# Gate and up products of a feed-forward step: both blocks' 512-column products ahead of both blocks' 256-column ones

## The chip, the cores and the metric

The kernel runs on one core of one Trainium2 chip. The metric is the device time of one execution in microseconds. Three runs of the kernel before gave 1592.47, 1592.77 and 1592.86 us, median 1592.77 us.

## The reference

Two transformer stacks follow each other on a sequence of 256 tokens of width 1024. The first has one layer (dilated attention, a bidirectional recurrence, and an expert-choice mixture of 16 experts). The second has two layers, and each layer is: feed-forward, mixer (differential attention, short convolution, linear recurrence), feed-forward. The change touches only the feed-forwards of the second stack, of which there are four:

```
D_MODEL = 1024; SEQ = 256; D_FF = 2816; DEPTH_2 = 2
def swiglu(x, w_gate, w_up, w_down):
    return (jax.nn.silu(x @ w_gate) * (x @ w_up)) @ w_down
# each layer: x = x + 0.5 * swiglu(rms_norm_2(x, norm), gate, up, down), mixer, and the same again
```

Everything is float32. The kernel keeps that precision by splitting each operand in a high and a low part and adding three products: high x high, high x low, low x high.

## The kernel before, in words

One program holds a stream for each engine. In the second stack, L is the layer (0, 1) and f the feed-forward in it (0, 1). `ffn(L, f, ...)` on TensorE (L1038) walks the 2816 features in 11 steps (`STEPS`) of 256 (`FS`). A step has a gate product and an up product (`weigh`, L1041), and each has two blocks `n` of 128 features. A block accumulates in a PSUM bank of its own, `bank(2 * r + n)`: gate in banks 0 and 1, up in banks 2 and 3. A block takes eight `long` products (L1049: high weights as the stationary operand, high and low tokens side by side, 512 columns), one for each 128 rows of the 1024 inputs, and eight `short` ones (L1053: low weights, high tokens, 256 columns), which add on the first 256 columns of the same bank. The last product of a `weigh` counts up `used[j]` (L1073), for which ScalarE waits before it copies half of the result out (`low`, L1511).

There are two branches. The first gate product of an `ffn` gets `fresh`: its tokens are only just being written, so it takes the long products of both blocks in an order written out by hand, then the shorts of both blocks. All the others take, for n = 0 and then for n = 1, eight longs and eight shorts.

`down` (L1085, products at L663 to L665, all 512 columns) multiplies the hidden block of the step before with the down weights. The order on TensorE is: gate(0) fresh, up(0), `rstd_rows`, gate(1), up(1), down(0), gate(2), up(2), down(1), and so on; up(s) is followed by down(s-1), and down by gate(s+1).

`rstd_rows` (L1075, four 128-column products at L1082) writes the reciprocal norms of the tokens as rows in bank 1, the bank of gate block n = 1. ScalarE copies them out twice (L1523, L1524), and the second copy counts up `r_done`. In its own order ScalarE comes to these copies only after `low(UP)` of step 0 (L1511) and after rounding the next up weights to their high part (L1501). TensorE's gate product therefore waits for `r_done` (L1068 to L1069) just before the longs of n = 1. The wait is in every gate product, but from the third step on its count has been reached long before.

Weights: SyncE loads 1 MB pieces in three buffers, ScalarE makes the high part (L1501), VectorE the low part (L2061), and TensorE waits for both before the first product on a piece (L1033).

Of the kernel before, what the change touches and what calls it, by code (L numbers as in the profile page):

```python
# [138 lines left out]
def two_blocks(nc, x_in, w_in, w_out, wg, wu, wd, relb, f1g, f1u, f1d, w_in2, w_out2, f2g, f2u, f2d,  # L139
               const, band, onehot, future, one, prm_in, fin_w, out):  # L140
    with ExitStack() as ctx:
# [47 lines left out]
        def bank(b, n=1):  # L189
            return ps[:, b * BANK:(b + n) * BANK]  # L190
# [165 lines left out]
        def by_cols(w):  # L356
            return w.rearrange("p (k n) -> p k n", k=KD)
# [48 lines left out]
        def buf(f, r):  # L406
            return RUNS["ffn", f, r][0]
# [4 lines left out]
        def nth(L, f, r, s):  # L412

            return PIECES[buf(f, r)] * L + RUNS["ffn", f, r][1] + s

        def nth_last(L, f):
            return PIECES[f] * L + RUNS["last", f][1]
# [161 lines left out]
        def _(pe):  # L579
# [76 lines left out]
            def rows3(left, w, tiles, last, blocks=range(2)):  # L656

                (w_h, w_l), (left_h, left_l) = [by_rows(p) for p in w], left
                for k in blocks:
                    for t in tiles:  # L660
                        for n in range(2):
                            to, ts, ns = bank(4 + 2 * t + n), slice(t * P, t * P + P), slice(512 * n, 512 * n + 512)
                            pe.matmul(to, left_h[:, k, ts], w_h[:, k, ns], start=False, stop=False, skip_group_check=True)  # L663
                            pe.matmul(to, left_h[:, k, ts], w_l[:, k, ns], start=False, stop=False, skip_group_check=True)  # L664
                            mm = pe.matmul(to, left_l[:, k, ts], w_h[:, k, ns], start=False, stop=last and k == 1,  # L665
                                           skip_group_check=True)
                return mm


            def last_rows3(left, w, done):  # L670

                (w_h, w_l), (left_h, left_l), t = [by_rows(p) for p in w], left, TT - 1
                for n in range(2):
                    for k in range(2):
                        to, ts, ns = bank(4 + 2 * t + n), slice(t * P, t * P + P), slice(512 * n, 512 * n + 512)
                        pe.matmul(to, left_h[:, k, ts], w_h[:, k, ns], start=False, stop=False, skip_group_check=True)
                        pe.matmul(to, left_h[:, k, ts], w_l[:, k, ns], start=False, stop=False, skip_group_check=True)
                        mm = pe.matmul(to, left_l[:, k, ts], w_h[:, k, ns], start=False, stop=k == 1, skip_group_check=True)
                    mm.then_inc(done if n else sem["part_ps"], 1)
# [352 lines left out]
            def parts(j, n):  # L1032
                pe.wait_ge(raw_free[j], n + 2)  # L1033
                return wh[j], wl[j]
# [3 lines left out]
            def ffn(L, f, fresh, done):  # L1038
                q = STEPS * (2 * L + f)

                def weigh(s, r, fresh=None):  # L1041

                    j = buf(f, r)
                    w_h, w_l = [by_cols(p) for p in parts(j, nth(L, f, r, s))]
                    if fresh is None and not (r == UP and isinstance(s, int)):
                        pe.wait_ge(sem["added"], 2 * q + 2 * s - 1 + r)

                    def long(n, k):
                        pe.matmul(bank(2 * r + n).rearrange("p (m s) -> p m s", m=2), w_h[:, k, n * P:n * P + P], xT_hl[:, :, k, :],  # L1049
                                  start=k == 0, stop=False, skip_group_check=True)  # L1050

                    def short(n, k):
                        return pe.matmul(bank(2 * r + n)[:, 0:S], w_l[:, k, n * P:n * P + P], xTh[:, k, :], start=False,  # L1053
                                         stop=k == KD - 1, skip_group_check=True)

                    if fresh is not None:
                        for n, k in ((0, 0), (0, 1), (0, 2), (0, 3), (1, 0), (1, 1), (1, 2), (1, 3), (0, 4), (1, 4), (0, 5), (1, 5),
                                     (0, 6), (1, 6), (0, 7), (1, 7)):
                            if n == 0 and k % 2 == 0:
                                pe.wait_ge(sem["xT_lo"], fresh + k // 2 + 1)  # L1060
                            long(n, k)
                        for n in range(2):
                            for k in range(KD):
                                mm = short(n, k)
                    else:
                        for n in range(2):
                            if r == GATE and n == 1:
                                pe.wait_ge(sem["r_done"], 2 * L + f + 1)  # L1068
                            for k in range(KD):  # L1069
                                long(n, k)  # L1070
                            for k in range(KD):
                                mm = short(n, k)
                    mm.then_inc(used[j], 1)  # L1073

                def rstd_rows():  # L1075

                    pe.wait_ge(sem["masks_zero"], 4)
                    pe.wait_ge(sem["diag_act"], 3 * L + 2 * f + 2)
                    pe.wait_ge(sem["diag_dve"], 3 * L + 2 * f + 2)
                    pe.wait_ge(sem["added"], 2 * q + 1)  # L1080
                    for t in range(TT):
                        mm = pe.matmul(bank(1)[:, t * P:t * P + P], ones_p, diag[:, t, :], start=True, stop=True)  # L1082
                    mm.then_inc(sem["r_ps"], 1)

                def down(c, s, done=None):  # L1085
                    j, n = (buf(f, DOWN), nth(L, f, DOWN, s)) if done is None else (f, nth_last(L, f))
                    w = parts(j, n)
                    pe.wait_ge(sem["hid_done"], STEPS * (2 * L + f) + s + 1)
                    if done is None:
                        rows3((hidh[c], hidl[c]), w, range(TT), False).then_inc(used[j], 1)  # L1090
                    else:
                        rows3((hidh[c], hidl[c]), w, [0], True).then_inc(sem["half_done"], 1)
                        last_rows3((hidh[c], hidl[c]), w, done)

                weigh(0, GATE, fresh)
                weigh(0, UP)
                rstd_rows()
                with pe.Fori(0, STEPS // 2) as i:
                    weigh(2 * i + 1, GATE)
                    weigh(2 * i + 1, UP)  # L1100
                    down(0, 2 * i)
                    weigh(2 * i + 2, GATE)
                    weigh(2 * i + 2, UP)
                    down(1, 2 * i + 1)
                down(0, STEPS - 1, done)
# [1290 lines left out]
```

## Time and profile before

| What | Value |
|---|---|
| median of three runs | 1592.77 us |
| span of the profiled execution (first to last instruction) | 1591.9 us |
| TensorE matmul busy | 1427.9 us (90%) |
| VectorE busy | 851.2 us (53%) |
| ScalarE busy | 740.4 us (47%) |
| long products (L1049) | 1408, 353.0 us busy |
| short products (L1053) | 1408, 195.7 us busy |
| feed-forwards and mixers of the second stack | from about 634 us to the end |

The profile gives the profiled execution by its span, 1591.9 us; the median time is 0.9 us longer, which lies outside the first and the last instruction. Matmuls are pipelined: a matmul's own duration overlaps the next one's. What a stretch of matmuls costs is read from the distance of its start from the start of what follows, not from its busy time.

### The profile page before, as it was taken

The numbers are of one execution on the slowest core, as the hardware profiler recorded it, in microseconds if no ns is written. First come the engines' busy times: TensorE is split into PE (matmuls) and PEld (weight loads), VectorE is DVE, ScalarE is ACT, GpSimd is POOL, SyncE is SP. The second block draws the span as 40 slices with busy tenths as digits, with TensorE's granted clock in tenths as the row PEclk, the third lists the DMA queues.
The fourth block names the chain that finished last, engine by engine and source line by source line (L and its number), as shares of the span: only waits on it lengthen the run. The fifth ranks groups of instructions, "written<-read, shape, count | busy, mean of one in ns | idle before, by whom it ended". The sixth has DMA issues, their size and how long they took to land.

```text
span 1591.9 us, 23396 instructions
## 1 busy us (share of the span) xinstructions
PE 1427.9 (90%) x9300; PEld 1080.4 (68%) x9300; DVE 851.2 (53%) x1165; ACT 740.4 (47%) x876; POOL 31.3 (2%) x32
## 2 busy tenths in 40 slices
PE   7999888567666657999999999999999999999998
PEld 7998522111111112888889888888888889888887
DVE  4677522121121112866666876666866666876665
ACT  5564332221222223755565664444755565664444
POOL 0032000000000000000000000000000000000000
PEclk9999999988888999999999999999999999999999
DMA  7654999999999999665555356553665545356662
GB/s 238 197 177 167 423 404 427 428 427 427 427 427 427 427 427 372 220 208 186 184 159 185 106 190 198 192 186 117 228 202 193 184 155 190 106 184 197 193 192 79
DMA packets 164245, 400.39 MB, mean 252 GB/s; under 512 B 5784, under 2 KB 136264, under 8 KB 151752
## 3 DMA queue, kind: packets, MB, share of 16 engines
q1 hardware_dynamic: 164152, 399.30, 68.2%
q8 instruction: 54, 0.88, 0.2%
q14 instruction: 23, 0.19, 0.0%
q10 hardware_dynamic: 16, 0.01, 0.0%
HBM read 398.23 MB, written 1.06 MB: 251 GB/s over the span
## 4 chain that ended last, share of the span: by engine, by line
PE 72%; DMA 22%; DVE 3%; issue 1%; ACT 1%; another core or an unknown queue 1%; SPq 0%; DVEq 0%; ACTq 0%
PE ps L1049 20%; PE ps L1053 11%; PE ps L663 6%; PE ps L664 6%; PE ps L665 6%; DMA ring<-w_expert_down 6%; PE ps L943 3%; DMA work<-w_expert_up 3%; DMA work<-w_expert_gate 3%; DMA ring<-w_expert_gate 3%; DMA ring<-w_expert_up 3%; DMA work<-w_expert_down 3%; PE ps L638 3%; PE ps L639 3%; PE ps L640 3%
## 5 line engine op out<-in xcount | busy, mean ns | idle before, releaser
L2061 DVE TENSOR_TENSOR wl_sb<-raw_sb,wh_sb 128x2048 fp32r<-128x2048 f32 x162 | 370.9, 2292 | 167.9 <-ACT wh_sb L1501 167.8
L1049 PE MATMUL ps<-xT_both,wh_sb 128*128 128x512 f32 x1408 | 353.0, 393 | 4.9 <-DVE xT_both L1713 4.7
L1501 ACT ACTIVATE wh_sb<-raw_sb 128x2048 fp32r<-128x2048 f32 x162 | 309.1, 1909 | 51.1 <-PE ps L640 48.6
L1049 PEld LDWEIGHTS ps<-xT_both,wh_sb 128*128 128x128 f32 x1408 | 255.3, 189 | 54.9 <-DVE xT_both L1713 7.6
L1053 PEld LDWEIGHTS ps<-xT_both,wl_sb 128*128 128x128 f32 x1408 | 191.5, 190 | 13.5
L1053 PE MATMUL ps<-xT_both,wl_sb 128*128 128x256 f32 x1408 | 195.7, 282 | 0.0
L943 PE MATMUL ps<-ring,work 128*32 128x512 f32 x832 | 111.6, 664 | 58.9 <-DMA ring<-w_expert_up 26.9
L1511 ACT ACTIVATE xT_sb<-ps 128x512 f32<-128x512 f32 x88 | 52.5, 596 | 210.0 <-PE ps L1053 210.0
L663 PE MATMUL ps<-wh_sb,hidh_sb 128*128 128x512 f32 x368 | 144.3, 392 | 0.7 <-DVE wl_sb L2061 0.7
L664 PE MATMUL ps<-wl_sb,hidh_sb 128*128 128x512 f32 x368 | 143.7, 390 | 0.0
L2033 DVE COPY work<-ps 128x512 f32<-128x512 f32 x32 | 32.8, 1075 | 207.0 <-PE ps L943 207.0
L665 PE MATMUL ps<-wh_sb,hidl_sb 128*128 128x512 f32 x368 | 143.2, 389 | 0.0
L943 PE MATMUL ps<-work 128*32 128x512 f32 x576 | 84.6, 715 | 43.5 <-DMA work<-w_expert_up 24.9
L943 PEld LDWEIGHTS ps<-ring,work 128*32 128x32 f32 x832 | 25.3, 116 | 131.8 <-issue 67.0
L943 PEld LDWEIGHTS ps<-work 128*32 128x32 f32 x576 | 18.6, 122 | 97.0 <-issue 50.6
L638 PE MATMUL ps<-xT_both,wh_sb 128*128 128x256 f32 x288 | 83.1, 288 | 0.0
L639 PE MATMUL ps<-xT_both,wh_sb 128*128 128x256 f32 x288 | 81.5, 283 | 0.0
L640 PE MATMUL ps<-xT_both,wl_sb 128*128 128x256 f32 x288 | 81.4, 283 | 0.0
L663 PEld LDWEIGHTS ps<-wh_sb,hidh_sb 128*128 128x128 f32 x368 | 69.2, 188 | 15.3 <-DVE wl_sb L2061 1.5
L665 PEld LDWEIGHTS ps<-wh_sb,hidl_sb 128*128 128x128 f32 x368 | 69.1, 188 | 14.8
L664 PEld LDWEIGHTS ps<-wl_sb,hidh_sb 128*128 128x128 f32 x368 | 69.3, 188 | 12.7
L1526 ACT ACTIVATE work<-work 128x512 f32<-128x512 f32 x44 | 28.0, 636 | 106.9 <-DVE work L2085 106.9
(333 smaller groups left out, 2028.5 us busy)
## 6 DMA issues: line engine op xcount, KB each, us to landing
raw_sb<-ffn_gate SPq DMA_DIRECT2D x44, 1024.0 KB, 5.3
raw_sb<-ffn_up SPq DMA_DIRECT2D x44, 1024.0 KB, 5.3
raw_sb<-ffn_down SPq DMA_DIRECT2D x44, 1024.0 KB, 4.9
ring<-w_expert_gate SPq DMA_DIRECT2D x20, 2048.0 KB, 47.8
ring<-w_expert_up SPq DMA_DIRECT2D x16, 2048.0 KB, 49.6
ring<-w_expert_down SPq DMA_DIRECT2D x16, 2048.0 KB, 49.6
work<-w_expert_up SPq DMA_DIRECT2D x13, 2048.0 KB, 48.3
work<-w_expert_down SPq DMA_DIRECT2D x13, 2048.0 KB, 49.0
```

Of the source, the lines that this page charges most:

```text
L638: pe.matmul(to, w_h[:, k, fs], x_h[:, k, :], start=k == 0, stop=False)
L639: pe.matmul(to, w_h[:, k, fs], x_l[:, k, :], start=False, stop=False)
L640: mm = pe.matmul(to, w_l[:, k, fs], x_h[:, k, :], start=False, stop=k == KD - 1)
L663: pe.matmul(to, left_h[:, k, ts], w_h[:, k, ns], start=False, stop=False, skip_group_check=True)
L664: pe.matmul(to, left_h[:, k, ts], w_l[:, k, ns], start=False, stop=False, skip_group_check=True)
L665: mm = pe.matmul(to, left_l[:, k, ts], w_h[:, k, ns], start=False, stop=last and k == 1, skip_group_check=True)
L943: mm = pe.matmul(bank(b + n)[j * CAP:j * CAP + CAP, :], stationary[:, Q4 * h + j, :], w[:, j, 512 * n:512 * n + 512], start=h == 0, stop=h ...
L1049: pe.matmul(bank(2 * r + n).rearrange("p (m s) -> p m s", m=2), w_h[:, k, n * P:n * P + P], xT_hl[:, :, k, :], start=k == 0, stop=False, s ...
L1053: return pe.matmul(bank(2 * r + n)[:, 0:S], w_l[:, k, n * P:n * P + P], xTh[:, k, :], start=False, stop=k == KD - 1, skip_group_check=True)
L1501: nc.scalar.activation(wh[j], raw[j], ACT.Copy).then_inc(sem["w_hi"], 1)
L1511: nc.scalar.activation(f_low[r], split(r)[:, :, 1, :], ACT.Copy).then_inc(sem["low_done"], 1)
L2061: dve.tensor_tensor(wl[j], raw[j], wh[j].bitcast(F32), ALU.subtract).then_inc(raw_free[j], 1)
```

## The change

The loop over the two blocks is cut in two in the second branch: the longs of both blocks come first, then the shorts of both. The wait for `r_done` stays just before the longs of n = 1.

```
                     else:
                         for n in range(2):
                             if r == GATE and n == 1:
                                 pe.wait_ge(sem["r_done"], 2 * L + f + 1)
                             for k in range(KD):
                                 long(n, k)
+                        for n in range(2):
                             for k in range(KD):
                                 mm = short(n, k)
                     mm.then_inc(used[j], 1)
```

## Rows read from the trace of the kernel before

**Rows 1.** Head of the page, and its first section: busy us (share) xinstructions.

```profile
span 1591.9 us, 23396 instructions
...
PE 1427.9 (90%) x9300; PEld 1080.4 (68%) x9300; DVE 851.2 (53%) x1165; ACT 740.4 (47%) x876; POOL 31.3 (2%) x32
```

**Rows 2.** Costliest groups: line, engine, tiles, xcount | busy us, mean ns | idle before.

```profile
L1049 PE MATMUL ps<-xT_both,wh_sb 128*128 128x512 f32 x1408 | 353.0, 393 | 4.9 <-DVE xT_both L1713 4.7
...
L1053 PE MATMUL ps<-xT_both,wl_sb 128*128 128x256 f32 x1408 | 195.7, 282 | 0.0
```

**Rows 3.** TensorE's waits from 617 to 1592 us, the longest: total, times, longest.

```profile
PE ps L1049 <- DVE xT_both L1713: 4.7, 4, 1.2
```

**Rows 4.** Chain of waits, 661 to 680 us: start us, us, what.

```profile
662.86 1.81 PE ps L1049 x8
664.67 0.95 PE ps L1053 x8
665.63 1.84 PE ps L1049 x8
```

**Rows 5.** Timeline of TensorE, first gate and up of ffn(0, 0): start us, us.

```profile
633.95 4.27 PE L1049 MATMUL ps<-xT_both,wh_sb 128*128 128x512 f32 x16 [1.19 <-DVE xT_both L1713]
638.06 2.08 PE L1053 MATMUL ps<-xT_both,wl_sb 128*128 128x256 f32 x16
639.97 2.00 PE L1049 MATMUL ps<-xT_both,wh_sb 128*128 128x512 f32 x8
641.81 1.11 PE L1053 MATMUL ps<-xT_both,wl_sb 128*128 128x256 f32 x8
```

**Rows 6.** Timeline of TensorE, gate(1) of ffn(0, 0), behind `rstd_rows`.

```profile
645.92 2.10 PE L1049 MATMUL ps<-xT_both,wh_sb 128*128 128x512 f32 x8
647.86 1.11 PE L1053 MATMUL ps<-xT_both,wl_sb 128*128 128x256 f32 x8
648.81 2.04 PE L1049 MATMUL ps<-xT_both,wh_sb 128*128 128x512 f32 x8
650.69 1.11 PE L1053 MATMUL ps<-xT_both,wl_sb 128*128 128x256 f32 x8
```

**Rows 7.** Timeline of the weight loads: n = 1 longs of gate(1), all four feed-forwards.

```profile
648.75 1.68 PEld L1049 LDWEIGHTS ps<-xT_both,wh_sb 128*128 128x128 f32 x8
...
939.37 1.68 PEld L1049 LDWEIGHTS ps<-xT_both,wh_sb 128*128 128x128 f32 x8
...
1127.03 1.69 PEld L1049 LDWEIGHTS ps<-xT_both,wh_sb 128*128 128x128 f32 x8
...
1417.64 1.69 PEld L1049 LDWEIGHTS ps<-xT_both,wh_sb 128*128 128x128 f32 x8
```

**Rows 8.** Timeline of ScalarE, up to the second copy, all four feed-forwards.

```profile
645.76 0.60 ACT L1511 ACTIVATE xT_sb<-ps 128x512 f32<-128x512 f32 x1 [2.67 <-PE ps L1053]
646.25 1.91 ACT L1501 ACTIVATE wh_sb<-raw_sb 128x2048 fp32r<-128x2048 f32 x1
...
648.32 0.39 ACT L1524 ACTIVATE xT_sb<-ps 128x256 f32<-128x256 f32 x1
...
938.93 0.39 ACT L1524 ACTIVATE xT_sb<-ps 128x256 f32<-128x256 f32 x1
...
1126.59 0.39 ACT L1524 ACTIVATE xT_sb<-ps 128x256 f32<-128x256 f32 x1
...
1417.20 0.39 ACT L1524 ACTIVATE xT_sb<-ps 128x256 f32<-128x256 f32 x1
```

**Rows 9.** Timeline of VectorE: low part of the hidden block, before down(0).

```profile
655.80 0.69 DVE L2093 TENSOR_TENSOR hidl_sb<-work,hidh_sb 128x512 fp32r<-128x512 f32 x1
```

**Rows 10.** Timeline of TensorE in a mixer: 256-column products alone, for 30 us.

```profile
842.07 0.28 PE L640 MATMUL ps<-xT_both,wl_sb 128*128 128x256 f32 x1
842.19 0.28 PE L638 MATMUL ps<-xT_both,wh_sb 128*128 128x256 f32 x1
```

**Rows 11.** Windows view: us, busy us (x) by engine, PEclk, DMA share, GB/s.

```profile
616.70:1589.50 972.80, 961.65 (x5546) 833.80 (x5538) 652.37 (x797) 535.87 (x617) 2.35 (x7) 1.00 0.55 179
```

More of the change, by code:

```diff
@@ L1070, in weigh @@
                                 long(n, k)
+                        for n in range(2):
                             for k in range(KD):
```

## The prediction

> **What bounds the kernel now.** I read the page's head and busy times first. TensorE is busy for 1427.9 of 1591.9 us, no other engine for more than 851.2 us [rows 1]. The changed products are the 1408 longs and 1408 shorts [rows 2]. Of these, 1408 / 16 = 88 `weigh` calls: 11 steps, gate and up, four feed-forwards.
>
> Next, TensorE's waits in the second stack. The longest entry in 975 us is 4.7 us in four waits, the start of each feed-forward [rows 3]. TensorE hardly waits there, so what it saves or loses moves the end one for one. The granted clock over the stretch is 1.00, the 2.4 GHz level [rows 11].
>
> Then the chain of waits through a step, since busy times of matmuls overlap. Eight longs behind a `down` (longs behind longs) take 1.81 us; eight shorts 0.95 us; eight longs behind shorts 1.84 us [rows 4]. So there is a small toll when 512-column products follow 256-column ones: 0.03 us in a run of eight. All later steps repeat this.
>
> Last, the one semaphore wait that stands between the two blocks. It is not in the waits view, but the timelines show it: ScalarE's second copy of the norms ends at 648.32 + 0.39 = 648.71 us [rows 8], and the weight load of the n = 1 longs starts at 648.75 [rows 7]. The other three feed-forwards have the same 0.05 us: 939.32 and 939.37, 1126.98 and 1127.03, 1417.59 and 1417.64 [rows 7, 8]. In gate(1) TensorE thus already waits for `r_done`, and only just: its run of eight longs takes 650.69 - 648.81 = 1.88 us against 1.84 us, so the wait costs it about 0.04 us now [rows 4, 6]. The eight shorts of n = 0, issued from 647.86 to 648.81 us, are what covers it [rows 6].
>
> **The change part by part.** No instruction is added or removed. Order changes within 84 of the 88 calls (the four fresh ones have the new order already).
>
> *Calls without a real wait: 84 less the four gate(1) = 80.* Each loses one passage from shorts to longs in its middle. The n = 1 longs then follow longs: 1.84 becomes 1.81, a gain of 0.03 us (by rounding 0.02 to 0.04). The shorts stand as one run of 16. The fresh calls show that run: 639.97 - 638.06 = 1.91 us against two runs at 0.95 us, a loss of 0.01 (0 to 0.02) [rows 4, 5]. And the toll of the next product behind 16 shorts is not larger than behind eight: 641.81 - 639.97 = 1.84 us [rows 5]. Net 0.03 - 0.01 = 0.02 us a call, 80 x 0.02 = 1.6 us gained. The ends are 0 and 0.04 us a call, so 0 to 3.2 us; I take the middle, because unrounded starts in the trace give 1.841 and 1.8135 us for the two long runs and 1.912 us against 2 x 0.9525 us for the shorts, which is 0.0275 - 0.007 = 0.020.
>
> *The four gate(1) calls.* The wait keeps its place before the n = 1 longs, but the eight shorts that covered it are moved behind them. The chain that ends in `r_done` doesn't depend on them: up(0) ends, `low(UP)` starts at 645.76, L1501 at 646.25 for 1.91 us, the two copies, 648.71 [rows 8]. The first call of the kernel to end earlier is up(0), by 0.02 us, and this is in the 80. So `r_done` stays at 648.7 us, TensorE is through with the n = 0 longs at 647.86 and stands for 648.75 - 647.86 = 0.9 us. The n = 1 longs run when they run now, until 650.69 [rows 6]. Behind them come 16 shorts, 1.91 us, where eight took 0.95: up(1) begins 0.96 us later. Queued behind the waiting product is all of TensorE's stream. Four times 0.96 = 3.84 us lost. Against it, nothing: the toll of the n = 1 longs was already paid as waiting.
>
> Bounds of that. Downwards: ScalarE would have to come to its copies sooner, and its wait before L1511 ended on the last short of up(0) [rows 8], so at best by the 0.02 us already counted; I put 0.90 us as the low end, from the length of the stand itself. Upwards: after the stand the stream has to start again. The eight longs just behind `rstd_rows` took 647.86 - 645.92 = 1.94 us against 1.88 us behind the present wait [rows 6]; 0.06 us more gives 1.02 us. So 3.6 to 4.1 us for the four, value 3.84.
>
> *What could absorb the 0.96 us.* Only a later wait of TensorE on work that doesn't itself hang on TensorE. Down(0) is next; its hidden block is ready at 655.80 + 0.69 = 656.49 us [rows 9], and TensorE comes to it at 657.23 us now, at 658.2 us then. It didn't wait and won't, so there is nothing to take up. The waits at the next feed-forward's start [rows 3] are on norms of results that TensorE has just made; they move along.
>
> *DMA and the other engines.* SyncE's loads wait for VectorE's low parts, not for a place within a `weigh`; `used` is counted up at the last product in either order. Their cover, TensorE's length of step, shrinks by 0.04 us in a step. ScalarE and VectorE are idle for a third and more of the stretch [rows 11], so I cost this at nothing.
>
> Sum: -1.6 + 3.84 = +2.24 us. Against the profiled execution: span 1591.9 + 2.2 = 1594.1 us. The median is 0.9 us above that span, which the change doesn't touch: 1592.77 + 2.24 = 1595.0 us, +0.14%.
>
> A rule is to be weighed against the run of 16 shorts. In the mixer, 256-column products alone start every 0.12 us (842.07, 842.19) with no drift in 30 us [rows 10]. The Trainium skill, "TensorE: Matmul & The Clock Gate", section "Wait — 56ns, not 53.3ns?", says that with hardware decode off the sequencer spends about 62 ns on each MATMUL. If a weight load cost the same, a pair would take 124 ns by an estimate from that page, and a long run of shorts would fall to that pace. No row shows such a pace, and by the row the run costs nothing more. The rival that the rule gives is the third below.
>
> **The rivals.**
>
> First, the wait stays covered. Then only the gain is left: 1592.77 - 84 x 0.02 = 1591.1 us, no measurable change. For it speaks that no wait on `r_done` is in the waits view [rows 3]. Against it stand four pairs of rows 0.05 us apart [rows 7, 8]. It would need `r_done` 0.9 us earlier.
>
> Second, on the slower side: the stand comes and the regrouping gives nothing. The toll of 0.03 us would then belong not to the passage but to each new run on another bank, which is left as it is. Decision point: the n = 1 longs following longs still take 1.84 us. Price 3.84 to 4.1 us, 1596.6 to 1596.9 us, slower by over 0.2%. For it: every 1.84 us run in the trace both follows shorts and begins another bank. Against it: `down` begins another bank at each third or sixth product, and gate runs behind it also change bank, at 1.81 us [rows 4].
>
> Third, long runs of shorts are slower. The two decimals of [rows 10] leave room for 0.125 us in place of 0.12. If each of the eight further shorts in a run cost 0.005 us more, that is 8 x 0.005 x 84 = 3.4 us at the most; at half of it, 1.7 us on top of the sum, the time is 1596.7 us. Against it: 16 shorts in 1.91 us in the fresh call [rows 5]. The 62 ns of the page would give, by estimate, 8 x 4 ns x 84 = 2.7 us.
>
> A fall of the granted clock during the stand I hold unlikely: TensorE idles 1.19 us at 633.95 us [rows 5] in a stretch whose clock is 1.00 [rows 11].
>
> **How the numbers follow.** This kernel's runs differ by 0.4 us, so about 0.2%, 3.2 us, is what can be told from no change. The forecast, 1595.0 us, has 0.81; its own range is 1594.0 (gain 0.035 us a call, stand 0.93 us) to 1596.0. The covered wait has 0.04, the useless regrouping 0.08, the sequencer 0.03, something not seen here 0.04 (split between faster and slower, a little more slower). Same: 0.81 + 0.04, less 0.02 for the forecast's upper edge = 0.83. Slower (above 1595.96): 0.08 + 0.03 + 0.02 + 0.02 = 0.15. Faster (below 1589.6): 0.02. The range is 1593.4 to 1596.8: down to a gain of 0.04 us a call, up to the second rival's end.
>
> **What would show it.** In the changed profile: ScalarE's L1524 as releaser of L1049, four times about 0.7 to 0.9 us; the distance from the first long to the first short of a gate call without wait 3.63 us and of an up call 3.65 us; 16 shorts in 1.91 us; every middle step 0.04 us shorter. It is wrong if steps shorten by more than 0.08 us or not at all, or if up(1) doesn't begin about 0.94 us later than the 651.64 us of now.

## The result, and the profile after

The changed kernel takes 1595.25 us (median of 21 runs, 1593.57 to 1597.78), the kernel before 1592.86 us in the runs beside it (median of 21). The ratio is 1.0014, with a 95% interval of 1.0008 to 1.0020. The kernel became slower by 0.14%. The interval leaves out 1, but the change is less than the 0.2% that the prediction took as the least that can be told from no change.

The 0.9 us between the median time before and the span of its profiled execution are not, as was taken, the time outside the first and the last instruction. Where both numbers of one execution are there, the time is about 1.8 us above the span (1595.69 and 1593.9 us for the changed kernel). So, by an estimate from that, the profiled execution of the kernel before took 1591.9 + 1.8 = 1593.7 us, 0.9 us more than the median one. The predicted difference doesn't depend on it.

The profile says more than the times do. Ahead of the second stack, the mixture of experts ends a little earlier or later in each execution (the first long product of the feed-forwards starts between 631.1 and 633.9 us in the profiles of this study). So for each kernel I take the stretch from the start of the first long product to the start of the last product of the last feed-forward (L678). It stands in the view of a source line: duration ns min/median/max, then first and last start in us. Before:

```profile
L1049 PE MATMUL ps<-xT_both,wh_sb x1408: 387/389/506, 633.9 to 1574.5; 128*128 128x512 f32 x176
...
L678 PE MATMUL ps<-wh_sb,hidl_sb x16: 388/389/389, 815.4 to 1586.3; 128*128 128x512 f32 x16
```

After:

```profile
L1049 PE MATMUL ps<-xT_both,wh_sb x1408: 387/389/506, 633.6 to 1575.4; 128*128 128x512 f32 x176
...
L678 PE MATMUL ps<-wh_sb,hidl_sb x16: 388/389/389, 815.6 to 1588.3; 128*128 128x512 f32 x16
```

The stretch went from 952.4 to 954.7 us: +2.3 us. Lines after L1070 are one further down in the changed kernel. And this profile reaches the second stack 0.38 us sooner (633.57 us, where [rows 5] have 633.95), so 0.38 us is added to the changed one's start times before the two profiles are compared.

TensorE's waits of the changed kernel from 617 us on, where [rows 3] had one long entry, show a second one, ScalarE's second copy of the norms:

```profile
PE ps L1049 <- DVE xT_both L1714: 4.7, 4, 1.2
PE ps L1049 <- ACT xT_sb L1525: 2.9, 4, 0.7
```

The timeline of TensorE around gate(1) of the first feed-forward (start us, us), against [rows 5, 6]:

```profile
639.58 3.82 PE L1049 MATMUL ps<-xT_both,wh_sb 128*128 128x512 f32 x16
643.23 2.08 PE L1053 MATMUL ps<-xT_both,wl_sb 128*128 128x256 f32 x16
645.15 0.61 PE L1083 MATMUL ps<-diag_sb,xT_sb 128*128 128x128 f32 x4
645.51 2.10 PE L1049 MATMUL ps<-xT_both,wh_sb 128*128 128x512 f32 x8
648.35 2.12 PE L1049 MATMUL ps<-xT_both,wh_sb 128*128 128x512 f32 x8 [0.73 <-ACT xT_sb L1525]
650.30 2.07 PE L1053 MATMUL ps<-xT_both,wl_sb 128*128 128x256 f32 x16
652.21 3.82 PE L1049 MATMUL ps<-xT_both,wh_sb 128*128 128x512 f32 x16
```

The first half of gate(1) runs straight into the wait, and TensorE idles there (such an idle time in front of a wait is called a stand here). The shorts that stood there come behind the second half as one run of 16. Up(1) begins 652.21 - 633.57 = 18.64 us after the first long product, where it began 651.64 - 633.95 = 17.69 us after it: 0.95 us later. The stand itself is the predicted 0.9 us: eight longs behind `rstd_rows` take 1.94 us, so the first half is through at 645.51 + 1.94 = 647.45 us, and the second begins at 648.35. The waits view says 0.73 us because it counts from the modelled end of the last long product, which overlaps the next one's place. ScalarE's timeline shows that its chain is where it was, against [rows 8]: with the 0.38 us added, each start lies within 0.04 us of the old one. The weight load of the second half follows 0.05 us behind the end of the last copy, as in [rows 7]:

```profile
645.35 0.60 ACT L1512 ACTIVATE xT_sb<-ps 128x512 f32<-128x512 f32 x1 [2.64 <-PE ps L1053]
645.84 1.91 ACT L1502 ACTIVATE wh_sb<-raw_sb 128x2048 fp32r<-128x2048 f32 x1
647.64 0.37 ACT L1524 ACTIVATE xT_sb<-ps 128x256 f32<-128x256 f32 x1
647.90 0.39 ACT L1525 ACTIVATE xT_sb<-ps 128x256 f32<-128x256 f32 x1
...
648.34 0.76 PEld L1049 LDWEIGHTS ps<-xT_both,wh_sb 128*128 128x128 f32 x4 [1.17 <-ACT xT_sb L1525]
```

The chain of waits now leaves TensorE there, where that of the kernel before stayed on it without a break (start us, us, what):

```profile
645.84 1.91 ACT wh_sb L1502
647.75 0.27 ACT xT_sb L1524
648.02 0.28 ACT xT_sb L1525
...
648.35 2.12 PE ps L1049 x8
650.46 1.91 PE ps L1053 x16
652.38 3.65 PE ps L1049 x16
...
663.41 3.63 PE ps L1049 x16
```

Its last rows show the small gain: 16 longs behind a `down` take 3.63 us and behind shorts 3.65, where two runs of eight took 1.81 or 1.84, and 1.84 [rows 4]. In the 3.63 us the second eight begin another bank and pay nothing for it, which already speaks against the second rival, that the toll belongs to the bank. The granted clock is unchanged, 1.00 from 616.7 to 1592.5 us.

### The profile page after: what moved, and what is told of

Its sections match the earlier page's. It is cut to its first block, busy times and chain, and to the rows that moved or that the text cites. A ratio compares the mean times of both kernels' runs of the same rounds, so it can differ in the third digit from the quotient of the medians.

```text
span 1593.9 us, 23396 instructions
## 1 busy us (share of the span) xinstructions
PE 1430.5 (90%) x9300; PEld 1082.2 (68%) x9300; DVE 851.8 (53%) x1165; ACT 740.5 (46%) x876; POOL 31.3 (2%) x32
## 4 chain that ended last, share of the span: by engine, by line
PE 70%; DMA 23%; DVE 3%; ACT 2%; issue 2%; another core or an unknown queue 0%; SPq 0%; DVEq 0%; ACTq 0%
PE ps L1049 20%; PE ps L1053 11%; PE ps L663 6%; PE ps L664 6%; PE ps L665 6%; DMA ring<-w_expert_down 6%; PE ps L943 3%; DMA ring<-w_expert_up 3%; DMA ring<-w_expert_gate 3%; DMA work<-w_expert_up 3%; DMA work<-w_expert_down 3%; DMA work<-w_expert_gate 3%; PE ps L638 3%; PE ps L640 3%; PE ps L639 3%
## 5 line engine op out<-in xcount | busy, mean ns | idle before, releaser
L1049 PE MATMUL ps<-xT_both,wh_sb 128*128 128x512 f32 x1408 | 338.0, 391 | 7.9 <-DVE xT_both L1714 4.7
L1049 PEld LDWEIGHTS ps<-xT_both,wh_sb 128*128 128x128 f32 x1408 | 260.3, 188 | 63.9 <-DVE xT_both L1714 7.6
L1053 PEld LDWEIGHTS ps<-xT_both,wl_sb 128*128 128x128 f32 x1408 | 180.5, 191 | 6.9
L1053 PE MATMUL ps<-xT_both,wl_sb 128*128 128x256 f32 x1408 | 182.6, 283 | 0.0
L943 PE MATMUL ps<-ring,work 128*32 128x512 f32 x832 | 115.9, 687 | 56.8 <-DMA ring<-w_expert_up 26.5
L943 PE MATMUL ps<-work 128*32 128x512 f32 x576 | 81.2, 690 | 40.7 <-DMA work<-w_expert_up 24.5
L640 PE MATMUL ps<-xT_both,wl_sb 128*128 128x256 f32 x288 | 81.4, 283 | 0.0
```

What stands on the lines that cost most here:

```text
L640: mm = pe.matmul(to, w_l[:, k, fs], x_h[:, k, :], start=False, stop=k == KD - 1)
L943: mm = pe.matmul(bank(b + n)[j * CAP:j * CAP + CAP, :], stationary[:, Q4 * h + j, :], w[:, j, 512 * n:512 * n + 512], start=h == 0, stop=h ...
```

## The experiments

Twelve kernels beside the changed one and the one before. "Second stack" is the stretch above. All ratios are to the kernel before, run on the same chip beside each; its medians there were 1592.70 to 1593.08 us.

| Kernel | median us | ratio (95%) | second stack us | gate(1), us |
|---|---|---|---|---|
| before | 1592.86 | | 952.4 | 5.72 to 5.74 |
| changed | 1595.25 | 1.0014 (1.0008 to 1.0020) | 954.7 | 6.69 to 6.70 |
| odd_gates_as_before | 1590.85 | 0.9990 (0.9981 to 0.9999) | 951.4 | 5.69 to 5.73 |
| half_cover | 1593.86 | 1.0009 (1.0000 to 1.0019) | 953.4 | 6.21 to 6.22 |
| copies_first_new_order | 1591.10 | 0.9991 (0.9982 to 1.0000) | 950.6 | 5.67 |
| copies_first_old_order | 1591.88 | 0.9995 (0.9986 to 1.0004) | 952.5 | 5.67 to 5.69 |
| wait_ahead_of_all_longs | 1604.24 | 1.0072 (1.0058 to 1.0086) | 969.6 | 7.03 to 8.52 |
| wait_ahead_copies_first | 1594.93 | 1.0014 (1.0005 to 1.0023) | 954.8 | 5.64 to 5.67 |
| up_only | 1593.10 | 0.9998 (0.9989 to 1.0007) | 951.5 | 5.73 |
| runs_of_four | 1595.46 | 1.0019 (1.0010 to 1.0029) | 955.2 | 5.73 to 5.74 |
| runs_of_two | 1591.77 | 0.9993 (0.9983 to 1.0002) | 951.3 | 5.68 to 5.72 |
| alternating | 1599.24 | 1.0036 (1.0022 to 1.0050) | 959.5 | 5.72 to 5.75 |
| step_regrouped | 1597.46 | 1.0026 (1.0016 to 1.0037) | 958.5 | 5.67 to 5.69 |
| step_regrouped_not_last | 1589.67 | 0.9977 (0.9968 to 0.9986) | 950.2 | 5.67 to 5.69 |

Gate(1) is counted from its first product to the first product behind it; in the two kernels with the wait ahead the stand lies before that and is not in it. Where a kernel's times and its stretch disagree by a few tenths, the stretch is the finer measure. It too comes from one execution each: what lies outside the feed-forwards' products differs by up to 0.3 us from profile to profile.

### Is the loss in gate(1) alone?

**odd_gates_as_before**

```
-                        for n in range(2):
...
+                            if not apart:
+                                for k in range(KD):
+                                    mm = short(n, k)
+                        if apart:
...
-                    weigh(2 * i + 1, GATE)
+                    weigh(2 * i + 1, GATE, apart=False)
```

> The changed kernel, but the gate products of odd steps (1, 3, 5, 7, 9), gate(1) among them, keep the order of the kernel before. Stand theory (the loss is the eight shorts that no longer cover the wait for r_done in gate(1), 0.96 us in each of four feed-forwards, and all else is a gain of 0.02 us a call): gate(1) takes the 5.72 to 5.74 us of the kernel before, 64 calls keep the gain, so 1.3 us faster than the kernel before and 3.5 us faster than the changed one: about 1591.6 us. Rival (the loss is spread over all regrouped calls, for example because long runs of shorts or the new order itself slow the stream): 64 of 84 calls are still regrouped, so about three quarters of the loss of 2.4 us stays, 1594.6 us.

Measured: 1590.85 us, second stack 951.4 us, 1.0 us less than before and 3.3 us less than changed. The rival's 1594.6 us is out, since 64 of the 84 regrouped calls are still there and no loss is. Of the 1.3 us expected, 0.3 are missing; the calls themselves show 1.3 us, so the rest lies outside them. No wait on the copies is in the waits view, and gate(1) stands in its old form:

```profile
643.17 2.11 PE L1049 MATMUL ps<-xT_both,wh_sb 128*128 128x512 f32 x8
645.12 1.11 PE L1053 MATMUL ps<-xT_both,wl_sb 128*128 128x256 f32 x8
646.07 2.00 PE L1049 MATMUL ps<-xT_both,wh_sb 128*128 128x512 f32 x8
```

**half_cover**

```
                             if r == GATE and n == 1:
+                                for k in range(KD // 2):
+                                    mm = short(0, k)
                                 pe.wait_ge(sem["r_done"], 2 * L + f + 1)
...
-                            for k in range(KD):
+                            for k in range(KD // 2 if r == GATE and n == 0 else 0, KD):
                                 mm = short(n, k)
```

> The changed kernel, but in gate products four of the eight shorts of n = 0 stay ahead of the wait for r_done and the longs of n = 1. Stand theory: the loss falls in proportion to what covers the wait, so gate(1) takes 6.70 - 4 x 0.12 = 6.22 us, half way between the 5.73 us of the kernel before and the 6.70 us of the changed one; 4 x 0.48 = 1.9 us less than the changed kernel, and the 36 other gate products are as long as before (5.56 us): 1594 us. Rival (a stand of any length has a fixed price, or the order within gate(1) matters): gate(1) at 6.7 us or at 5.73 us.

Measured: gate(1) 6.21 to 6.22 us, the other gate products 5.56 us, second stack 953.4 us. Four shorts give back 0.48 us each time, and the stand shrinks to 0.27 us:

```profile
645.94 0.63 PE L1053 MATMUL ps<-xT_both,wl_sb 128*128 128x256 f32 x4
646.84 2.11 PE L1049 MATMUL ps<-xT_both,wh_sb 128*128 128x512 f32 x8 [0.27 <-ACT xT_sb L1527]
```

So the stand has no fixed price; each short ahead of the wait is worth its 0.12 us.

### Is it ScalarE's chain that decides?

**copies_first_new_order** and **copies_first_old_order** (the same edit on either kernel)

```
-                    if not last:
-                        hi(buf(f, UP), nth(L, f, UP, s + 1))
                     if first:
                         act.wait_ge(sem["r_ps"], 2 * L + f + 1)
...
+                    if not last:
+                        hi(buf(f, UP), nth(L, f, UP, s + 1))
```

> The changed kernel, and in step 0 of each feed-forward ScalarE makes its two copies of the norms (and so r_done) ahead of rounding the next up weights (1.91 us) instead of behind it. Stand theory: r_done comes some 1.8 us earlier, at about 646.9 us where the n = 0 longs end at 647.9 us, no stand is left, also not the 0.05 us that the kernel before had: 84 x 0.02 + 4 x 0.05 = 1.9 us faster than before, 1590.9 us. Rival (the wait moves elsewhere): the up weights are rounded 0.65 us later, the hidden block of step 0 is ready at about 657.1 us when TensorE comes to down(0) at about 657.1 us; if that or up(1)'s low part is late by more than a little, TensorE stands there, in the extreme 0.65 us four times, 1593.5 us.

> The kernel before with the same move of ScalarE's two copies. Stand theory: it takes away only the 0.05 us that gate(1) loses on r_done now, four times 0.05 = 0.2 us: 1592.6 us, no measurable change; the regrouping is then worth 1.7 us between this and copies_first_new_order. Rival (the two copies or the later rounding matter by themselves): a change of more than 0.5 us either way.

Measured: with the new order 1591.1 us and 950.6 us, 4.1 us below the changed kernel and 1.7 us below the one before; with the old order 952.5 us, no change: gate(1) did get shorter, by 0.23 us over the four as expected, but up(0) of one feed-forward took 0.12 us longer. In the chain of waits of copies_first_new_order, TensorE goes through gate(1) without a break, and through to down(0), where the rival had put a new wait:

```profile
645.36 0.45 PE ps L1083 x4
645.80 3.67 PE ps L1049 x16
649.48 1.91 PE ps L1053 x16
651.39 3.65 PE ps L1049 x16
655.04 1.91 PE ps L1053 x16
656.96 0.28 PE ps L663
```

The first product of down(0) takes 0.28 us instead of 0.23, so in it the later hidden block costs 0.05 us at most. Between the two kernels with copies first the regrouping is worth 1.9 us.

**wait_ahead_of_all_longs**

```
+                        if r == GATE:
+                            pe.wait_ge(sem["r_done"], 2 * L + f + 1)
                         for n in range(2):
-                            if r == GATE and n == 1:
-                                pe.wait_ge(sem["r_done"], 2 * L + f + 1)
```

> The changed kernel with the wait for r_done ahead of all 16 longs instead of between the eight longs of n = 0 and of n = 1. Stand theory: nothing covers ScalarE's chain any more, the eight longs of n = 0 (1.81 us) come behind the wait too: 4 x 1.81 = 7.2 us more than the changed kernel, 1602.5 us, and gate(1) takes about 8.5 us. Rival (the wait isn't what costs; its time is given back later, or the loss is in the order of the products): within 1 us of the changed kernel.

Measured: 1604.24 us, 9.0 us more than the changed kernel instead of 7.2; in the profiled execution 14.9 us more. TensorE's waits on the copies sum to 10.5 us against 2.9, so the stands grew by 7.6 us, about as worked out:

```profile
PE ps L1049 <- ACT xT_sb L1525: 10.5, 4, 2.7
```

But something came on top. The 16 longs took 5.4 us (647.69 to 653.06), where copies_first_new_order has 3.67:

```profile
644.50 0.61 PE L1083 MATMUL ps<-diag_sb,xT_sb 128*128 128x128 f32 x4
647.69 5.53 PE L1049 MATMUL ps<-xT_both,wh_sb 128*128 128x512 f32 x16 [2.59 <-ACT xT_sb L1525]
653.06 2.07 PE L1053 MATMUL ps<-xT_both,wl_sb 128*128 128x256 f32 x16
```

The windows view of the four places shows why (us, busy us by engine, then PEclk, DMA share, GB/s). The granted clock fell to 0.50, which is 1.2 GHz of 2.4, at every one of the four stands: in two feed-forwards 0.3 and 0.7 us after TensorE had gone on, in the other two while it still stood (it went on at 942.43 and 1133.79 us):

```profile
942.00:945.40 3.40, 2.97 (x7) 2.43 (x8) 3.27 (x3) 2.27 (x5) 0.00 (x0) 0.50 0.60 190
1133.10:1139.90 6.80, 6.11 (x14) 4.84 (x15) 5.48 (x5) 4.87 (x7) 0.00 (x0) 0.50 0.79 257
1430.10:1433.50 3.40, 3.40 (x10) 2.62 (x9) 3.16 (x4) 2.29 (x3) 0.00 (x0) 0.50 0.44 124
648.40:651.80 3.40, 3.40 (x10) 2.63 (x9) 2.91 (x4) 2.29 (x3) 0.00 (x0) 0.50 0.67 198
```

TensorE had products in 15.9 of these 17 us, which at half clock is 7.9 us of time lost by an estimate; the 14.9 us less the 7.6 of the stands leave 7.3. Neither theory had this: the stand is confirmed, the size fails.

That is the profiled execution, 1609.78 us. The other four took 1602.66, 1603.93, 1604.24 and 1604.67 us. The changed kernel's median and the 7.6 us of the stands make 1602.85 us, so they have at most 1.8 us on top, where gate(1) in the profile was longer by 1.4 to 2.9 us in each feed-forward. By these times they have room for about one such fall each and not for four, though the order of the instructions, and with it the stands, is the same.

**wait_ahead_copies_first** (the same with ScalarE's copies ahead)

> wait_ahead_of_all_longs with ScalarE's two copies ahead of rounding the up weights. Stand theory: r_done comes 1.8 us earlier, the stand shrinks from 2.7 to about 1.0 us; gate(1) 6.65 us, the granted clock stays 1.00 through the feed-forwards: 1594.7 us. Rival (any wait ahead of all longs costs the clock, whatever its length): again stretches at half clock and over 1600 us.

Measured: 1594.93 us, 954.8 us; the clock stays 1.00 in all four feed-forwards, with stands of 0.79 to 0.88 us:

```profile
645.72 3.92 PE L1049 MATMUL ps<-xT_both,wh_sb 128*128 128x512 f32 x16 [0.79 <-ACT xT_sb L1523]
```

So a wait in this place doesn't by itself take the clock. In the profiled executions stands of 0.7 to 0.9 us left it at 1.00, and four of 2.6 to 2.7 us came with its fall. The length alone doesn't decide, since by their times the other four executions of wait_ahead_of_all_longs mostly kept the clock through the same stands; what else does isn't shown. The two kernels also ran on different chips.

### What is the small toll?

**up_only**

```
...
+                            if r == GATE:
+                                for k in range(KD):
+                                    mm = short(n, k)
+                        if r == UP:
+                            for n in range(2):
...
```

> Only the 44 up products are regrouped; the gate products, and with them the wait for r_done and its cover, are as in the kernel before. Theory (a toll of 0.0275 us in the first five 512-column products behind a run of 256-column ones, less 0.007 us for the first short of a run): each up product 0.02 us shorter (5.566 in place of 5.586 us), 0.9 us in all, 1591.9 us; gate(1) as before, 5.72 to 5.74 us. Rival (the gain of regrouping was never in these products): up products of 5.586 us, no difference in the trace.

Measured: no difference in the times (the 0.9 us expected are within the interval). In the trace each up product is 5.567 us against 5.587, 0.9 us over 44, gate products as before, second stack 951.5 us. The gain is in the regrouped product itself, and the second rival of the prediction falls with it.

**runs_of_four**, **alternating**, **runs_of_two** (w = 4, 1, 2)

```
...
+                            for k0 in range(0, KD, w):
+                                for k in range(k0, k0 + w):
+                                    long(n, k)
+                                for k in range(k0, k0 + w):
+                                    mm = short(n, k)
```

> The kernel before with more passages inside a block: four longs, four shorts, four longs, four shorts, instead of eight and eight; the banks change where they did. Passage theory: each run of longs behind shorts pays the first four tolls (0.023 us), each run of shorts starts 0.007 us early: about 0.027 us more a call, 84 x 0.027 = 2.2 us, 1595.0 us. With a fixed toll of 0.0275 us a passage it is 0.04 us a call, 3.4 us. Bank rival (the toll belongs to a new bank): no new toll within a bank, only 84 x 2 x 0.007 = 1.1 us of discount, 1591.6 us.

> The kernel before with one long and one short in turn through each block. If the toll sits in the first longs behind any short, each long pays only its first part (0.006 us) and each short starts 0.007 us early: 0.03 us a call less than before, 2.3 us, 1590.4 us. If each passage has a fixed toll of 0.02 us net: 14 more passages a call, 84 x 14 x 0.02 = 24 us, 1616 us. If the toll belongs to the bank: 84 x 14 x 0.007 = 8 us faster, 1584.5 us.

> As alternating, with two longs and two shorts in turn. Toll in the first longs behind any short: 0.0155 us for a run of two longs, less 0.007 us for the run of shorts; eight runs of each in a call against two before: 7 x 0.0155 - 8 x 0.007 = 0.053 us against 0.0275 - 0.013 = 0.0145, so 0.04 us a call more, 3.3 us, 1596.1 us. Fixed toll of 0.02 us a passage: six more passages, 84 x 6 x 0.02 = 10 us, 1602.9 us. Toll of the bank: 84 x 6 x 0.007 = 3.4 us faster, 1589.4 us.

Measured, as the length of a middle gate and up product and the `down` behind them, each from its first product's start to the start of what follows, as an average over the feed-forwards (a passage, in the theories, is the place where one kind of product follows the other):

| Kernel | gate us | up us | down us |
|---|---|---|---|
| before | 5.559 | 5.587 | 5.468 |
| runs_of_four | 5.587 | 5.613 | 5.487 |
| runs_of_two | 5.563 | 5.573 | 5.450 |
| alternating | 5.640 | 5.650 | 5.503 |

The bank rival is out: it had runs_of_four at 1591.6 us, and it took 1595.46. Within one bank, four longs and four shorts take 1.41 us (1005.64 to 1007.05), where half of eight and eight in the kernel before is (1.84 + 0.95) / 2 = 1.395 us.

```profile
1005.64 1.09 PE L1049 MATMUL ps<-xT_both,wh_sb 128*128 128x512 f32 x4
1006.57 0.64 PE L1053 MATMUL ps<-xT_both,wl_sb 128*128 128x256 f32 x4
1007.05 1.09 PE L1049 MATMUL ps<-xT_both,wh_sb 128*128 128x512 f32 x4
```

With runs of four the passage theory holds for the calls (0.027 us more expected, 0.028 and 0.026 measured). In the second stack it misses 0.6 us, which lie in `down`: 0.019 us in each. But neither form of it holds further down. Runs of two were to cost 3.3 us and gained 1.1; alternating was to gain 2.3 (or to cost 24) and cost 7.1. Alternating, a long product takes 0.23 to 0.24 us until the next start:

```profile
1005.98 0.40 PE L1049 MATMUL ps<-xT_both,wh_sb 128*128 128x512 f32 x1
1006.22 0.28 PE L1053 MATMUL ps<-xT_both,wl_sb 128*128 128x256 f32 x1
1006.34 0.40 PE L1049 MATMUL ps<-xT_both,wh_sb 128*128 128x512 f32 x1
1006.58 0.28 PE L1053 MATMUL ps<-xT_both,wl_sb 128*128 128x256 f32 x1
```

So the toll depends on the pattern of what went before, and I have no rule for it. What is shown is only this: in runs of eight and 16 it is paid once for each run of longs behind shorts, and two and two in turn costs no more than eight and eight. Its cause stays open.

### A version that beats both

**step_regrouped** (with copies first; both longs of gate and up, then the shorts of both, from step 2 on; the first pass of the loop is written out)

```
-                        weigh(2 * i + 1, GATE)
-                        weigh(2 * i + 1, UP)
+                        for part in ("long", "short"):
+                            weigh(2 * i + 1, GATE, part=part)
+                            weigh(2 * i + 1, UP, part=part)
```

> copies_first_new_order, and from step 2 on the longs of gate and up come first, then the shorts of gate and up (36 steps; the loop's first pass is written out for that). Toll theory: one more passage gone a step, 36 x 0.02 = 0.7 us less than copies_first_new_order; in the trace the second stack takes 949.9 us where that kernel took 950.6 and the kernel before 952.4: 1590.3 us, 2.5 us faster than before. Rival (a new wait): used of the gate product comes 3.6 us later, the low parts and the hidden block are made up to 1.8 us later; in a middle step the hidden block is ready 5.6 us before down wants it, so only a chain that grows by three times as much would show; then each step grows by 0.1 us or more, 1594 us and up.

Measured: 1597.46 us, slower. The middle steps did what they should, 0.02 us less each, and in none of them was there a new wait. The waits view has it in one place of each feed-forward:

```profile
PE ps L663 <- DVE hidl_sb L2107: 6.7, 4, 1.7
```

That is the last step. The 36 `down` products behind it, with the wait among them, took 10.17 us where the kernel before has 8.19, 7.9 us in the four feed-forwards. There `down` of the last hidden block follows its own gate and up products with only one `down` between, where every other block has a whole step; I had read the slack of a middle step for all.

**step_regrouped_not_last** (the last step back in the order of copies_first_new_order)

> step_regrouped with the last step back in the order of copies_first_new_order (32 of 44 steps have all longs first, steps 2 to 9). In the last step down follows at once on the hidden block that the step makes, and there TensorE stood 1.7 us in each feed-forward. Theory: with that gone only the toll's gain is left, 32 x 0.02 = 0.6 us less than copies_first_new_order; the second stack takes 950.0 us in the trace against 952.4 of the kernel before: about 1590.3 us, no wait on the hidden block. Rival: the stand moves to the down product before it or to the next piece of weights, and the second stack stays above 952 us.

Measured: 1589.67 us (1588.59 to 1590.90), ratio 0.9977 (0.9968 to 0.9986), second stack 950.2 us. The wait on the hidden block is gone. A middle step in the timeline:

```profile
660.99 7.42 PE L1049 MATMUL ps<-xT_both,wh_sb 128*128 128x512 f32 x32
668.25 4.00 PE L1053 MATMUL ps<-xT_both,wl_sb 128*128 128x256 f32 x32
...
677.55 7.42 PE L1049 MATMUL ps<-xT_both,wh_sb 128*128 128x512 f32 x32
```

677.55 - 660.99 = 16.56 us a step, against 16.61 before (0.04 from the regrouping within the calls, 0.02 from this). It is the fastest kernel of the study, 3.0 us below the one before in the times, 2.2 us in the second stack of the profiles, which is at the edge of the interval of the times (2.2 to 5.1 us). Most of it was there with copies_first_new_order: the order across gate and up adds 0.4 us in the second stack (950.6 to 950.2 us), and the intervals of the two kernels' ratios overlap.

## Why the prediction was right

The predicted time was 1595.0 us, measured 1595.25 us; the predicted difference was +2.24 us, measured +2.39 us between the medians and +2.3 us in the second stack. By its steps:

*The four gate(1) calls*, 3.84 us predicted. Gate(1) went from 5.72, 5.73, 5.74 and 5.74 us to 6.70, 6.69, 6.70 and 6.69 us: 3.85 us in all. `r_done` stayed where it was, TensorE's weight load waited for it, and nothing later took the loss up. That it is the uncovered wait is shown from three sides: put the cover back (odd_gates_as_before, half_cover), take the chain away (copies_first_new_order), or uncover more (both kernels with the wait ahead).

*The 80 other calls*, 1.6 us predicted. The 36 plain gate products shortened by 0.72 us, the 44 up products by 0.88 us: 1.60 us, 0.020 us each. What is left over in the second stack is 0.05 us on the slower side, within what profiles differ by.

*No later wait absorbs or adds.* Down(0) comes at 657.78 us in the changed profile, and its hidden block is ready at 655.39 + 0.68 = 656.07 us, 1.71 us sooner. Before, it was ready at 656.49 us [rows 9] for a `down` at 657.23 us, 0.74 us sooner. The slack grew by the 0.97 us that TensorE comes later. The other waits of a microsecond or more in TensorE's list have their old sizes. VectorE's last step and TensorE's first product of `down`:

```profile
655.39 0.68 DVE L2094 TENSOR_TENSOR hidl_sb<-work,hidh_sb 128x512 fp32r<-128x512 f32 x1
...
657.78 0.40 PE L663 MATMUL ps<-wh_sb,hidh_sb 128*128 128x512 f32 x1
```

*DMA and other engines at nothing.* Right: TensorE's list has no new wait on a piece of weights, and none on ScalarE or VectorE other than that on L1525.

*The sequencer.* 16 shorts took 1.91 us; even 32 in a row in step_regrouped_not_last took 3.83 us, 0.12 us each. So the rival of slower long runs is out. The estimate of 124 ns a pair, worked out in the prediction from the 62 ns of the Trainium skill, "TensorE: Matmul & The Clock Gate", section "Wait — 56ns, not 53.3ns?", is not borne out by this trace: a pair of weight load and 256-column product takes 120 ns. Which of its two assumptions fails, the decode setting or the cost of a weight load, no run here shows.

*What was not so good.* The second rival rested on the toll belonging to a bank, which the 3.63 us runs of the changed kernel, up_only and runs_of_four refute. The low end that the prediction gives for its own forecast is mis-added: a gain of 0.035 us in 80 calls and four stands of 0.93 us make 1592.77 - 2.80 + 3.72 = 1593.7 us and not 1594.0. "Differ by 0.4 us" came from three runs of the kernel before; 21 of them differ by 2.9 us (1592.07 to 1594.92), so that the two medians agree with the sum to 0.15 us is in part luck, and it is the trace that bears the terms out. The toll itself was sized rightly for runs of eight and 16 because the trace of before had both; as a rule for other patterns it failed. Of the signs named, the wait showed up as 0.73 us (2.9 us in four) in the waits view, at the lower end of "about 0.7 to 0.9". And the clock: I called a fall unlikely from one idle of 1.19 us, which was right for 0.73 us, and wait_ahead_of_all_longs shows that 2.6 us can go otherwise.

## What to carry to other kernels

A group of instructions that stands ahead of a semaphore wait is the wait's cover, even where the view of waits lists nothing: look for pairs in which the releasing instruction ends a few hundredths of a microsecond before the waiting one starts. When a regrouping gains little in each of many places, look for the few places where the same order did another job, and treat these apart, or shorten the chain behind the wait. Check slack at the first and the last pass of a loop as well as in the middle.

## What the runs showed of the hardware that was not expected

In the profiled execution of wait_ahead_of_all_longs, each of the four stands of TensorE of 2.6 to 2.7 us between dense products came with a stretch of 3.4 to 6.8 us at a granted clock of 0.50, which began between 0.7 us before the stand's end and 0.7 us after it. There it cost about as much again as the stands had grown (7.3 beside 7.6 us). By their times, the other four executions had about one such stretch at most. Stands of 0.3 to 1.2 us left the clock at 1.00 in the profiles of the changed kernel, half_cover and wait_ahead_copies_first.

A 512-column product starts every 0.227 us behind its like, and a 256-column one every 0.120 us. Mixed, the sum of one of each is not constant: 0.347 us inside long runs, 0.348 us on average in runs of two, 0.353 us alternating one by one. The `down` behind them, 24 products of 512 columns, is 0.018 us shorter than in the kernel before with runs of two and 0.035 us longer with alternation.
